# Down products as three rounded products, their weights split as the expert begins, and gate and up weights in runs of eight rows

### Which function is being tuned?

```
def swiglu(x, w_gate, w_up, w_down):
    return (silu(x @ w_gate) * (x @ w_up)) @ w_down     # w_gate, w_up: 1024 x 256; w_down: 256 x 1024

ffn = sum over 8 chosen of 64 experts of swiglu(x, w_gate[e], w_up[e], w_down[e]) * weight
      + swiglu(x, w_sh_gate, w_sh_up, w_sh_down)        # one shared expert, for all rows
out = layer_norm(alpha * x + ffn)
```

### What was edited?

The down weights get the treatment of gate and up: `d_high` is a rounded copy (ScalarE), `d_low` the rest (VectorE), in two pieces of 1024 columns, made as the expert begins, ahead of the next expert's four gate and up pieces. The hidden rows are split too, and each down product becomes three. Gate, up and router weights are loaded with eight consecutive rows of the matrix per partition; the columns of x1 are stored in the order that fits, and undone where the residual is added.

```diff
-                            (wr[:], g.w_router[0].rearrange("(k p) n -> p k n", p=P)
+                            (wr[:], g.w_router[0].rearrange("(p k) n -> p k n", k=KT)
...
-                    nc.gpsimd.tensor_tensor(x1[u][:], res[u][:], ln_b[:], ALU.add).then_inc(x1_ready, 1)
+                    nc.gpsimd.tensor_tensor(x1[u][:].rearrange("t (k p) -> t p k", k=KT), by_row(res[u][:]),
+                                            by_row(ln_b[:]), ALU.add).then_inc(x1_ready, 1)
...
                 sp.dma_start(raw_gu[u][:, at * WD:(at + 1) * WD].rearrange("p (k f) -> p k f", f=F),
-                                 w.rearrange("(k p) f -> p k f", p=P)).then_inc(gu_in[u], 16)
+                                 w.rearrange("(p k) f -> p k f", k=KT)).then_inc(gu_in[u], 16)
...
-                held(sp, downed, first * 2 + 2 * SH, g.passed)
+                held(sp, d_split, e * DP, g.passed)
                 load_d(1 - u, of(g.w_down, e))
...
-                held(pe, h_kept, n + 1, g.passed)
+                held(pe, h_split, n + 1, g.passed)
...
                     for k in range(F // P):
-                        mm = nc.tensor.matmul(y_ps[half][:], hT[:, k, :], down[:, w(half, k)], start=(k == 0),
+                        nc.tensor.matmul(y_ps[half][:], h_high[:, k, :], d_high[:, w(half, k)], start=(k == 0), stop=False)
+                        nc.tensor.matmul(y_ps[half][:], h_high[:, k, :], d_low[:, w(half, k)], start=False, stop=False)
+                        mm = nc.tensor.matmul(y_ps[half][:], h_low[:, k, :], d_high[:, w(half, k)], start=False,
                                               stop=(k == F // P - 1))
...  ScalarE
+            def cast_d(u, loads):
+                act.wait_ge(d_in[u], loads * 16)
+                for k in range(DP):
+                    nc.scalar.copy(d_high[:, u * WD + k * D:u * WD + (k + 1) * D], down[u][:, k * D:(k + 1) * D]
+                                   ).then_inc(d_cast, 1)
             def begin(e, u, i, first, last):
                 if not isinstance(e, int) or e:
                     held(act, gated, first + SH, g.passed)
+                if not isinstance(e, int) or e:
+                    held(act, downed, first * 2 + (2 * SH - 2), g.passed)
+                    cast_d(u, i + (2 - u))
                 if not last:
                     cast_gu(1 - u, 1 if isinstance(e, int) and e == 0 else i + 2)
...
-                nc.scalar.copy(hT[:], h_ps[:, 0:F].rearrange("p (k t) -> p k t", k=F // P)).then_inc(h_kept, 1)
+                nc.scalar.copy(h_high[:], h_ps[:, 0:F].rearrange("p (k t) -> p k t", k=F // P)).then_inc(h_kept, 1)
...  VectorE
+            def split_d(e, u):
+                for k in range(DP):
+                    dve.wait_ge(d_cast, e * DP + (k + 1))
+                    at = slice(u * WD + k * D, u * WD + (k + 1) * D)
+                    nc.vector.tensor_tensor(d_low[:, at], down[u][:, k * D:(k + 1) * D], d_high[:, at], ALU.subtract
+                                            ).then_inc(d_split, 1)
...
             def begin(e, u, i, first, last):
+                if not isinstance(e, int) or e:
+                    split_d(e, u)
                 if not last:
                     split_gu(e + 1, 1 - u)
...  VectorE, last in a block's body, after keep_y
+                dve.wait_ge(h_kept, n + 1)
+                nc.vector.tensor_tensor(h_low[:], h_ps[:, 0:F].rearrange("p (k t) -> p k t", k=F // P), h_high[:],
+                                        ALU.subtract).then_inc(h_split, 1)
```

More of the change, by code:

```diff
@@ L1080, in mix_and_route @@
         real = lambda t: 0 <= t < TT
+        by_row = lambda t: t.rearrange("t (p k) -> t p k", k=KT)
         halves = [slice(0, 512), slice(512, D)]
@@ L1115, in _ @@
                     load_o(1)
-            for dst, src in ((wr[:], g.w_router[0].rearrange("(k p) n -> p k n", p=P)),
+            for dst, src in ((wr[:], g.w_router[0].rearrange("(p k) n -> p k n", k=KT)),
                              (ln_g[:], g.ln1_g[0].partition_broadcast(P)), (ln_b[:], g.ln1_b[0].partition_broadcast(P)),
@@ L1591, in experts @@
         raw_gu = [sb(f"gu_raw{u}", [P, GU]) for u in range(2)]
-        down = sb("down_w", [P, 2 * WD])
+        down = [sb(f"down_raw{u}", [P, WD]) for u in range(2)]
+        d_high, d_low = sb("down_high", [P, 2 * WD], F32R), sb("down_low", [P, 2 * WD], F32R)
         gu_high = [sb(f"gu_high{u}", [P, GU], F32R) for u in range(2)]
@@ L1596, in experts @@
         x_high, x_low = sb("x_highT", [P, KT, P], F32R), sb("x_lowT", [P, KT, P], F32R)
-        hT = sb("hiddenT", [P, F // P, P])
+        h_high, h_low = sb("hidden_highT", [P, F // P, P], F32R), sb("hidden_lowT", [P, F // P, P], F32R)
         sg, hid = sb("silu_gate", [P, F]), sb("hidden", [P, F])
@@ L1610, in experts @@
         rows_of = lambda t: P if t < QT else TAIL
+        by_row = lambda t: t.rearrange("t (p k) -> t p k", k=KT)
+        own_by_row = x_own[:].rearrange("t (k p) -> t p k", k=KT)
         bank = lambda n: ctx.enter_context(nc.psum_tensor(n, [P, 512], F32))
@@ L1614, in experts @@
         (token_ready, scattered, index_ready, index_made, now_ready, to_ready, x_arr, x_turned, xt_high, xt_low, gu_in0, gu_in1,
-         d_in0, d_in1, gu_cast, gu_split, gated, silu_ready, h_ready, h_turned, h_kept, downed, y_act, y_dve,
+         d_in0, d_in1, gu_cast, gu_split, d_cast, d_split, gated, silu_ready, h_ready, h_turned, h_kept, h_split, downed, y_act, y_dve,
          y_out, y_added0, y_added1) = sems(
@@ L1618, in experts @@
             "xt_high", "xt_low", "gu_in0", "gu_in1", "d_in0", "d_in1", "gu_cast", "gu_split",
-            "gated", "silu_ready", "h_ready", "h_turned", "h_kept", "downed", "y_act", "y_dve", "y_out", "y_added0",
+            "d_cast", "d_split", "gated", "silu_ready", "h_ready", "h_turned", "h_kept", "h_split", "downed", "y_act", "y_dve", "y_out", "y_added0",
             "y_added1")
@@ L1623, in experts @@
         PIECE = [slice(n * D, (n + 1) * D) for n in range(PIECES)]
+        DP = F // P
         MOST = NBLK - SH - 1
@@ L1662, in load_gu @@
                     sp.dma_start(raw_gu[u][:, at * WD:(at + 1) * WD].rearrange("p (k f) -> p k f", f=F),
-                                 w.rearrange("(k p) f -> p k f", p=P)).then_inc(gu_in[u], 16)
+                                 w.rearrange("(p k) f -> p k f", k=KT)).then_inc(gu_in[u], 16)
             def load_d(u, w):
-                sp.dma_start(down[:, u * WD:(u + 1) * WD].rearrange("p (k f) -> p k f", f=D),
+                sp.dma_start(down[u][:].rearrange("p (k f) -> p k f", f=D),
                              w.rearrange("(k p) f -> p k f", p=P)).then_inc(d_in[u], 16)
-            sp.sem_inc(d_in[1], 16)
             of = lambda w, e: w[0][ds(e, 1)].rearrange("a r c -> (a r) c")
@@ L1680, in next_gu, with next_d @@
                 load_gu(1 - u, of(g.w_gate, e + 2), of(g.w_up, e + 2))
-            def next_d(e, u, first):
-                held(sp, downed, first * 2 + 2 * SH, g.passed)
+            def next_d(e, u):
+                held(sp, d_split, e * DP, g.passed)
                 load_d(1 - u, of(g.w_down, e))
@@ L1704, in pair @@
                 for u in (1, 0):
-                    _, (first,) = nc.values_load_multi_w_load_instructions(
-                        g.bounds[0:1, ds(i * 2 + (1 - u), 1)], (sp.engine,), min_val=0, max_val=MOST)
                     if gu_left or u:
-                        next_d(i * 2 + (2 - u), u, first)
+                        next_d(i * 2 + (2 - u), u)
                     if gu_left - 1 + u > 0:
@@ L1829, in body @@
                 if m is not None:
-                    held(pe, d_in[u], own * 16 + (i * 16 + 16), g.passed)
+                    held(pe, d_split, own * DP + (i * (2 * DP) + (2 - u) * DP), g.passed)
                     project(n - 1, own if u else 1 - own)
@@ L1843, in begin @@
                 if isinstance(e, int) and e == 0:
-                    pe.wait_ge(d_in[0], 16)
-                else:
-                    held(pe, d_in[1 - u], (i + (1 if u else 2)) * 16, g.passed)
+                    pe.wait_ge(d_split, DP)
             turn(0)
             blocks(pe, body, begin)
-            pe.wait_ge(d_in[0], (E // 2 + 1) * 16)
+            pe.wait_ge(d_split, (E + 1) * DP)
             project(last_block(pe) + (SH - 1), 0)
@@ L1885, in body @@
                 act.wait_ge(h_turned, n + 1)
-                nc.scalar.copy(hT[:], h_ps[:, 0:F].rearrange("p (k t) -> p k t", k=F // P)).then_inc(h_kept, 1)
+                nc.scalar.copy(h_high[:], h_ps[:, 0:F].rearrange("p (k t) -> p k t", k=F // P)).then_inc(h_kept, 1)
             cast_gu(0, 1)
             turned(0)
+            cast_d(0, 1)
             blocks(act, body, begin)
@@ L1930, in keep_y @@
                         nc.vector.scalar_tensor_tensor(
-                            out=y[half][:], in0=x_own[:, half * 512:(half + 1) * 512], scalar=ALPHA, in1=y_ps[half][:],
-                            op0=ALU.mult, op1=ALU.add).then_inc(kept, 1)
```

(8 more changed lines are left out.)

### What did one profiled run look like?

The page is one execution under the profiler, slowest core; times in us unless marked ns, Lnnn a source line. Parts: engine busy times, 40 slices in busy tenths (PEclk is TensorE's granted clock), DMA queues, the critical chain, the costliest instruction groups (busy, mean ns, idle before and its releaser), DMA issues. The chain is left out here.

```text
span 4206.8 us, 67735 instructions
## 1 busy us (share of the span) xinstructions
PE 3690.5 (88%) x21000; PEld 2518.2 (60%) x21001; DVE 2153.5 (51%) x4082; ACT 1617.4 (38%) x3323; POOL 1345.6 (32%) x1087
## 2 busy tenths in 40 slices
PE   7999995888879988969965879999999999999991
PEld 4444443666646656647853556667676666667660
DVE  1700995777755545536873235544444443443446
ACT  1011111666644434436631134433333433333433
POOL 0112210000033333323324744444444444444444
PEclk9999997999989989989977989999999999999996
DMA  3003335333089999983315469987888977787886
GB/s 112 20 24 146 138 97 125 71 80 68 2 322 408 409 381 374 401 351 107 106 53 176 137 207 253 275 238 196 218 225 227 268 170 192 190 209 176 230 203 192
DMA packets 362907, 818.10 MB, mean 194 GB/s; under 512 B 32665, under 2 KB 212121, under 8 KB 327383
## 3 DMA queue, kind: packets, MB, share of 16 engines
q0 software_dynamic: 121760, 487.71, 38.3%
q1 hardware_dynamic: 240958, 327.91, 24.8%
HBM read 659.79 MB, written 156.10 MB: 194 GB/s over the span
## 5 line engine op out<-in xcount | busy, mean ns | idle before, releaser
L1750 POOL DMA_INDIRECT y_s<-y_rows,scatter_now x322 | 546.4, 1697 | 414.2 <-DVE scatter_now L1938 231.4
L1815 PE MATMUL y_ps<-down_w,hiddenT 128*128 (+1 forms) x1416 | 639.9, 595 | 1.3 <-DVE y_rows L1939 1.3
L1824 PE MATMUL gate_up_ps<-gu_high,x_highT 128*128 128x512 f32 x1416 | 573.7, 405 | 31.6 <-DVE x_lowT L1914 21.5
L198 PE MATMUL p_bank<-xT,wcol 128*128 128x512 f32 (+1 forms) x1600 | 595.5, 532 | 2.6 <-ACT rows L300 1.1
L1826 PE MATMUL gate_up_ps<-gu_high,x_lowT 128*128 128x512 f32 x1416 | 557.5, 394 | 0.0
L1825 PE MATMUL gate_up_ps<-gu_low,x_highT 128*128 128x512 f32 x1416 | 555.8, 392 | 0.0
L198 PEld LDWEIGHTS p_bank<-xT,wcol 128*128 128x128 f32 x1600 | 280.1, 192 | 301.0 <-issue 298.1
L1815 PEld LDWEIGHTS y_ps<-down_w,hiddenT 128*128 128x128 f32 x1416 | 256.0, 191 | 257.8 <-issue 257.5
L1742 POOL DMA_INDIRECT x_rows<-x_s,gather_now x179 | 179.7, 1004 | 583.5 <-DVE gather_now L1908 525.0
L1920 DVE TENSOR_TENSOR gu_low<-gu_raw,gu_high 128x1024 fp32r<-128x1024 f32 x260 | 301.1, 1221 | 110.7 <-ACT gu_high L1863 105.4
L1948 DVE TENSOR_TENSOR hidden<-silu_gate,gate_up_ps 128x256 f32<-128x256 f32 x177 | 74.3, 420 | 515.3 <-ACT silu_gate L1881 515.3
(11 more groups left out here) (280 smaller groups left out, 5737.0 us busy)
## 6 DMA issues: line engine op xcount, KB each, us to landing
gu_raw<-in_w_gate_dram SPq DMA_DIRECT2D x64, 1024.0 KB, 11.7
gu_raw<-in_w_up_dram SPq DMA_DIRECT2D x64, 1024.0 KB, 15.4
down_w<-in_w_down_dram SPq DMA_DIRECT2D x64, 1024.0 KB, 6.7
wcol<-in_w_in_dram SPq DMA_DIRECT2D x20, 512.0 KB, 4.0
x_s<-x SPq DMA_DIRECT2D x17, 512.0 KB, 3.0
x_own_rows<-x_s SPq DMA_DIRECT2D x17, 512.0 KB, 3.9
out_dram<-rows POOLq DMA_DIRECT2D x8, 1024.0 KB, 7.7
x_res<-in_x_prompt_dram SPq DMA_DIRECT2D x16, 512.0 KB, 4.9
```

Source lines behind the costliest of these rows:

```text
L198: mm = nc.tensor.matmul(bank[c][:, 0:n], wcol[u][:, k, :], xT[:, k, s:s + n], start=(k == 0), stop=(k == KT - 1))
L1750: pool.indirect_dma_start(out=g.y[half], out_offset=bass.IndirectOffsetOnAxis(ap=to[half][:], axis=0), in_=y[half][:], in_offset=None, com ...
L1815: mm = nc.tensor.matmul(y_ps[half][:], hT[:, k, :], down[:, w(half, k)], start=(k == 0), stop=(k == F // P - 1))
L1824: nc.tensor.matmul(out, x_high[:, k, :], both(gu_high, k), start=(k == 0), stop=False)
```

### What were the times without the change?

| | before |
|---|---|
| time, median of 3 | 4208.65 us |
| the profiled execution: time (its span) | 4206.8 us |
| PE (TensorE) busy | 3690.5 us, 88% |
| PEld (weight loads) busy | 2518.2 us, 60% |
| DVE (VectorE) busy | 2153.5 us, 51% |
| ACT (ScalarE) busy | 1617.4 us, 38% |
| POOL (GpSimd) busy | 1345.6 us, 32% |
| window 3000 to 3400 us: PE, DVE, ACT, POOL busy | 393.67, 182.03, 157.81, 172.50 us |
| the same window: granted clock, DMA share, GB/s | 1.00, 0.86, 229 |
| window 3400 to 3800 us: PE busy | 396.31 us |
| window 2600 to 3000, 3800 to 4050 us: PE busy | 393.02, 243.58 us |

### What was expected?

The prediction took TensorE to bound the expert stage (busy 396 of 400 us). Beginnings +120, other routed blocks -67 and lighter DMA traffic -20 summed to +33 us, about 4242 us, between 4170 and 4300 us in 8 of 10 cases.

### What happened to the run time?

Change in run time: +3.4%.

The changed kernel takes 4354.93 us (median of 4 runs, 4345.1 to 4360.85) against 4208.15 us: a ratio of 1.0342, 95% interval 1.0325 to 1.0359. It is 147 us slower.

A forecast was written before the change was run, and what follows sets the result against it.

The forecast's parts named there:

- Down products: On TensorE, twelve rounded products take 2.74 us where four full-float ones took 3.43 us: 0.69 us less per block.
- Beginnings: As an expert begins, VectorE's two extra pieces start the next block 1.6 us later; 64 x 1.9 = +120 us.
- The 97 other blocks: Routed blocks that begin no expert each gain 0.69 us from the down products: 97 x 0.69 = -67 us.
- Lighter DMA traffic: Longer gate and up runs shorten the DMA's work; TensorE idles only some 23 us from 2600 to 4050: -20 us.
- its strongest form: Gathers and scatters land sooner, VectorE splits earlier, beginnings cost only 0.5 us more: about 4145 us; chance of faster 0.24.
- Shared blocks: The 17 shared blocks give nothing, since GpSimd's scatters set the pace there at 10.35 us a block.

### Why was the prediction right in its direction and wrong in its size?

The forecast was 4242 us, slower by 33 us; the kernel took 4354.93 us, slower by 147 us.

**The main cause.** Two delays as an expert begins, and a slower clock behind both. First, the gather of the next x rows, which shares the DMA engines with the weight loads, lands late: TensorE waits 85 us for gathers between 2500 and 4250 us, where it waited 10. Second, VectorE, with two more pieces to subtract, is late with the hidden rows and with the rest of x: TensorE waits 83 us for it, where it waited 6. Runs that take out one part at a time show both. With the eight-row layout alone the kernel takes 4314.7 us against 4212.1 us (+103 us); with that layout but every row loaded as its own run of 1 KB, and by four transfers instead of two, it takes 4200.9 us. With the split of the down weights alone it takes 4292.0 us (+80 us). Out of the changed kernel, the layout gives back 63 us and the split 40 us. The two do not add (103 + 80 = 183, measured 147); that a stall of one also covers a wait of the other is likely, but not shown.

**Down products: right.** Twelve rounded products in place of four full ones were to save 0.69 us a block. Where no beginning is near, a block fell from 10.01 to 9.33 us, by 0.68.

**Beginnings: right in kind, too high.** Two more pieces ahead of VectorE's four were to make a beginning 1.6 us longer, 1.9 us on average, after the products' gain of 0.69 us: a stall of some 2.3 to 2.6 us. The 62 beginnings measured went from 10.47 to 11.88 us, by 1.41. But of that VectorE's stall is only 1.2 us (0.14 us a block before, 1.34 us after); the lower clock (some 0.3 us) and a wait for the gather (0.2 us), neither of them in the sum, make up for a part. With the two pieces cut to 32 columns the beginnings went back to 10.44 us.

**The 97 other blocks: the step that failed.** "The 97 other routed blocks give 97 x 0.69 = -67 us" counted every block behind a beginning as a gain. Only 50 of the 96 measured gained. The 46 right behind a beginning lost 1.81 us each, 83 us in all, where the sum had them at -32 us: 115 us, which is as much as the whole forecast was off. (The beginnings came out some 35 us under their term, and the -20 us for lighter DMA traffic did not come.) Of the 1.81 us, 1.4 us are TensorE's longer wait for the gather and some 0.9 us the lower clock, less the 0.68 us gained; 0.2 us stay open. The row numbers of the next gather are copied by VectorE behind its six pieces, just when the last piece lets the next gate and up load go; the load is issued 1 us ahead of the gather, which then lands in 8.5 us on average instead of the 4.3 us of a block without loads. With the row numbers copied by GpSimd, and the six pieces kept, the kernel took 4280.5 us, 74 us less. With the gate and up load cut to an eighth it took 4261.6 us, 93 us less. In the kernel before, the next load waited for the down products of the beginning block and so went out some 2 us behind the gather. The change took that wait away; by the timelines VectorE ends later than those products in any case, but a run that only puts the wait back was not made.

**The clock: not in the sum at all.** In the changed kernel idle stretches of mostly 1 to 2 us on TensorE were often followed by 3.4 us at 1.2 instead of 2.4 GHz. Between 2500 and 4100 us the kernel spent 19.5 us at the lower level before and 129.7 us after, and up to its last routed block (4243 us) 139.9 us. At half rate, (139.9 - 19.5) / 2 = 60 us at most of the loss is this. So a stall counted at its own length is counted too small.

**Lighter DMA traffic: the wrong sign.** I took -20 us for it, and its strongest form was the way to a faster kernel. The DMA share did fall, from 0.86 to 0.77 between 3000 and 3400 us. But TensorE did not wait for the weights before, and what it does wait for, the gather in another queue, got slower: with the split of the down weights kept, a gather's packets in a beginning spread over 3.7 us with the layout and over 2.7 us without it. The layout was +103 us alone and +63 us on top of the split.

**Shared blocks: right.** They were to give nothing, and went from 11.61 to 11.48 us a block. The 10.35 us named for them was too short: it left out GpSimd's gather, 1.0 us a block.

### What carries over to other kernels?

Before a load is made faster, ask which transfers run beside it and whether anyone waits for the load itself: a burst of long runs that nobody needs soon can delay the shorter transfers that the critical path needs now, as the 103 us of the layout alone show. When work is put into one block of a pipeline, follow it one block further: what is issued behind it, and which load it lets go ahead. A stall on TensorE of a microsecond or two should be priced with the slow stretch that may follow it.

### What did the runs show of the hardware that I had not expected?

- Gate and up loads with runs of 8 KB land in 8.7 and 12.1 us instead of 11.7 and 15.4 us for runs of 1 KB, in the same order of issue, and yet slow what is beside them: a gather's packets are spread over 3.7 instead of 2.7 us, with 797 instead of 308 KB of other loads between. Issued ahead of the down load, as in the changed kernel, they land in 4.8 and 7.6 us, and the down load in 12.3 instead of 6.7 us: the order, which changed together with the split, is worth about as much as the length.
- A gather issued right behind the gate and up loads of 2 MB waits 4.4 us for its first packet, with either length of run, and 1.7 us without loads. With these loads cut to an eighth (256 KB) it still waits 4.05 us. I did not try what makes up this wait.
- VectorE's shared-expert result, with rows read at a stride of 128 floats, takes 1076 ns instead of 687 ns. The row of the groups by line of the kernel after:

```profile
L1951 DVE SCALAR_TENSOR_TENSOR y_rows<-x_own_rows,y_ps 128x512 f32<-128x512 f32 x32 | 34.4, 1076 | 5.6 <-PE y_ps L1820 4.3
```

It costs nothing here: the kernel with that order and rows loaded singly is at 0.9969 of the kernel before.
